# Two transformer blocks in float32 on one core: the modulation chunks of layer 0's attention moved from the odd to the even steps

### Which function is being tuned?

```python
def attend(q, k, v, scale):
    s = jnp.einsum("bqkgd,blkd->bkgql", q, k).astype(jnp.float32) * scale
    p = jax.nn.softmax(s, axis=-1).astype(v.dtype)
    return jnp.einsum("bkgql,blkd->bqkgd", p, v)

def layer(x, xc, silu_c, silu_cc, lp, rope_mla, rope_gqa, update_ctx):
    mod = (silu_c @ lp["w_mod"] + lp["b_mod"])[:, None, :]
    sh1, sc1, gt1, sh2, sc2, gt2 = jnp.split(mod, 6, axis=-1)
    modc = (silu_cc @ lp["w_mod"][:, :n_mod_c] + lp["b_mod"][:n_mod_c])[None, None, :]
    ...
    o_mla = blocked_attend(q_mla, ...)      # 8 heads, keys of context and sequence
    o_gqa = blocked_attend(q_gqa, ...)      # 8 heads
    ...
    oc_mla = attend(qc_mla, k_mla_c, v_mla_c, MLA_QK ** -0.5)   # context: its own keys alone
    oc_gqa = attend(qc_gqa, k_gqa_c, v_gqa_c, GQA_DIM ** -0.5)
```

### What was edited?

The list of the steps behind which a chunk is processed holds the even steps of each 16 in place of the odd ones. TensorE, ScalarE and VectorE all walk that list. The number of chunks, their order and their loads stay as they are. In even steps from 4 on the chunk's place is behind the products with the values and, in every fourth of them, behind four more transposes.

```diff
 MOD_STRIPS = 4
 MOD_ROWS = 32 * (MOD_STRIPS - 1) + 2
-MOD_FILLS = [16 * t + i for t in range(4) for i in range(1, 16, 2)]
+MOD_FILLS = [16 * t + i for t in range(4) for i in range(0, 16, 2)]
 FIRST_LOADS, OTHER_LOADS = 3, 35
```

### Where does the old version spend its time?

One profiled execution on the slowest core, in us unless ns is written; L12 is line 12 of the kernel. 1 busy time (PEld: TensorE's weight loads), 2 busy tenths in 40 slices (PEclk: granted clock), 3 DMA queues, 4 the chain that ended last, 5 costly groups with the idle time before them and its releaser, 6 DMA issues.

```text
span 2004.1 us, 31227 instructions
## 1 busy us (share of the span) xinstructions
PE 1885.0 (94%) x12063; PEld 1577.9 (79%) x12063; DVE 1163.5 (58%) x1802; ACT 933.8 (47%) x1427; POOL 197.0 (10%) x201
## 2 busy tenths in 40 slices
PE   5999999999998999999998889989998999899997
PEld 2875565788887888888774579989988888799996
DVE  3426566433446555523535555677744578789987
ACT  3327555333224333311437555455533656387682
POOL 4010001000011222210110000023301000100000
PEclk9999999999998999999998999989998999999999
DMA  9225678333332233232250037545556442544442
GB/s 303 96 78 168 195 226 264 96 94 94 89 105 85 87 102 98 90 115 95 93 160 6 1 96 188 183 133 182 192 177 222 127 127 86 167 148 147 139 138 104
DMA packets 262823, 265.36 MB, mean 132 GB/s; under 512 B 6310, under 2 KB 230928, under 8 KB 262720
## 3 DMA queue, kind: packets, MB, share of 16 engines
q1 hardware_dynamic: 257856, 249.32, 40.0%
q0 software_dynamic: 4416, 13.49, 2.1%
q10 hardware_dynamic: 448, 1.12, 0.2%
HBM read 262.81 MB, written 1.10 MB: 132 GB/s over the span
## 4 chain that ended last, share of the span: by engine, by line
PE 76%; DVE 12%; ACT 5%; DMA 3%; issue 2%; SPq 0%; DVEq 0%; ACTq 0%
PE bank L480 21%; PE bank L481 21%; PE bank L482 21%; PE bank L693 4%; DMA region<-in_w_mod 2%; DVE weights_fine L1838 2%; PE bank L710 2%; PE bank L474 2%; PE bank L538 2%; PE bank L527 2%; ACT weights_coarse L1137 2%; PE bank L700 1%; DVE region L2480 1%; DMA region<-in_w_in_ab 1%; DVE small L2163 1%
## 5 line engine op out<-in xcount | busy, mean ns | idle before, releaser
L1838 DVE TENSOR_TENSOR weights_fine<-region,weights_coarse 128x2048 fp32r<-128x2048 f32 (+2 forms) x181 | 417.8, 2308 | 366.2 <-ACT weights_coarse L1137 365.3
L1137 ACT CAST weights_coarse<-region 128x2048 fp32r<-128x2048 f32 (+3 forms) x185 | 354.9, 1918 | 338.4 <-PE bank L482 323.8
L480 PE MATMUL bank<-normed_coarse,weights_coarse 128*128 128x256 f32 (+1 forms) x1104 | 372.0, 337 | 12.3 <-issue 5.0
L481 PE MATMUL bank<-normed_fine,weights_coarse 128*128 128x256 f32 (+1 forms) x1104 | 371.3, 336 | 0.0
L482 PE MATMUL bank<-normed_coarse,weights_fine 128*128 128x256 f32 (+1 forms) x1104 | 371.1, 336 | 0.0
L480 PEld LDWEIGHTS bank<-normed_coarse,weights_coarse 128*128 128x128 f32 x1104 | 212.4, 192 | 34.0 <-issue 13.3
L482 PEld LDWEIGHTS bank<-normed_coarse,weights_fine 128*128 128x128 f32 x1104 | 212.3, 192 | 20.9
L481 PEld LDWEIGHTS bank<-normed_fine,weights_coarse 128*128 128x128 f32 x1104 | 212.4, 192 | 20.7
L480 PE MATMUL bank<-x_turned_coarse,weights_coarse 128*128 128x256 f32 x616 | 177.8, 289 | 8.7 <-DVE weights_fine L1838 4.2
L481 PE MATMUL bank<-x_turned_fine,weights_coarse 128*128 128x256 f32 x616 | 175.5, 285 | 0.0
L482 PE MATMUL bank<-x_turned_coarse,weights_fine 128*128 128x256 f32 x616 | 175.4, 285 | 0.0
(11 more groups left out here) (295 smaller groups left out, 3586.1 us busy)
## 6 DMA issues: line engine op xcount, KB each, us to landing
region<-in_w_mod SPq DMA_DIRECT2D x48, 1024.0 KB, 5.3
region<-in_w_up SPq DMA_DIRECT2D x44, 1024.0 KB, 5.1
region<-in_w_in_c SPq DMA_DIRECT2D x30, 1024.0 KB, 5.1
region<-in_w_in_ab SPq DMA_DIRECT2D x20, 1024.0 KB, 5.4
region<-in_w_in SPq DMA_DIRECT2D x32, 512.0 KB, 4.7
region<-in_w_down SPq DMA_DIRECT2D x16, 1024.0 KB, 5.0
region<-in_w_in SPq DMA_DIRECT2D x14, 1024.0 KB, 5.1
region<-in_w_in SPq DMA_DIRECT2D x16, 384.0 KB, 3.5
```

Of the source, the lines that this page charges most:

```text
L480: nc.tensor.matmul(o, sc, mc, start=first, stop=False)
L481: nc.tensor.matmul(o, sc, mf, start=False, stop=False)
L1137: nc.scalar.copy(w_co[:, p, 0:size], raw_w[:, s, 0:size]).then_inc(coarse_ready, 1)
L1838: nc.vector.tensor_tensor(w_fi[:, p, 0:size], raw_w[:, s, 0:size], w_co[:, p, 0:size].bitcast(F32), ALU.subtract).then_inc(fine_ready, 1)
```

### How long did it take before?

| | us |
|---|---|
| median of 3 runs | 2003.89 (2001.19 to 2007.61) |
| the profiled execution | 2005.95, span 2004.1 |
| TensorE matmuls busy | 1885.0 (94%) |
| TensorE weight loads busy (beside the matmuls) | 1577.9 (79%) |
| VectorE busy | 1163.5 (58%) |
| ScalarE busy | 933.8 (47%) |
| layer 0's attention | from about 199 to 343 |
| TensorE matmuls busy in 215 to 287 | 72.0 of 72 |
| granted TensorE clock in 215 to 345 | 1.00 (197 to 215: 0.91) |
| DMA share in 215 to 287; in 287 to 345 | 0.55 to 0.69; 0.89 to 0.94 |

### What did the forecast say?

The prediction took TensorE to bound layer 0's attention, its chunk covering the chain to ScalarE's copy. It summed 6.9 + 9.6 - 1.4 + 1 = 16 us and predicted 2020 us, range 2010 to 2027.

### Did it help?

New time over old: 1.0124, so slower.

The changed kernel takes 2029.11 us (median of 4 runs, 2026.51 to 2031.86) against 2005.11 us of the kernel before measured beside it. The ratio is 1.0124 (95% interval 1.0111 to 1.0138), so it is about 24 us slower.

What follows compares the result with a forecast made beforehand.

Steps and rivals of the forecast that it cites:

- TensorE bounds the attention: Layer 0's attention: TensorE alone sets the 5.16 us pair; the odd step's chunk covers the chain to ScalarE's copy.
- Forecast for 512 keys: Layer 0's attention, 512 keys: without the chunk's cover TensorE idles 0.49 us per pair, 6.9 us over some 14 pairs.
- TensorE's price of a chunk: Odd step of layer 0's attention: the modulation chunk takes 0.17 + 0.97 = 1.14 us of TensorE's time.
- Forecast for 256 keys: Layer 0's attention, 256 keys: TensorE reaches the products 0.60 us before the copy is ready, 9.6 us over 16 pairs.
- slower pairs hide the waits for chunk loads: Layer 0's attention: slower pairs also hide waits for chunk weights, taking 1.4 us off the loss.
- all of it is on the path that sets the end: After the attention, projection, Fourier and merge follow in order on TensorE, so the whole 16 us delays the end.
- the 1 us for first pair and tail: Layer 0's attention: the first pair and the tail add about 1 us to the loss.
- the strongest way to the other side: VectorE and ScalarE, without chunk copies between scores, shorten the chain by 0.5 to 0.6 us: about 2002 us; within 0.3% 0.07.

### Why the direction was right and the size too small

Main cause of the outcome: with the chunk moved behind the products with the values, TensorE waits in every pair of steps for ScalarE's copy of the turned softmax weights, because that copy stands in ScalarE's order behind the odd step's exponential. That is 0.69 us a pair with 512 keys and 0.85 us with 256, and 23.2 us in the view of waits. (A pair of steps runs from the start of one group of products with the values to the start of the next.) It is shown, not argued: with the chunk left in its new place and only the copy put ahead of the exponential in the odd steps, the kernel took 2004.65 us, ratio 0.9997 (0.9986 to 1.0009) to the kernel before, and the pairs fell from 5.80 to 5.11 us and from 4.24 to 3.39 us.

- Forecast: TensorE bounds the attention, and the chunk in the odd step covers the chain of score, maximum, exponential and copy. Right. With the chunk ahead of the products in the even step, where it covers that chain again, the kernel took 2001.46 us. Putting ScalarE's copy first in the kernel before, where the chain was covered, changed nothing (2003.82 us, ratio 0.9999).
- Forecast for 512 keys: 0.49 us a pair, 6.9 us in all. Mis-sized; the step that failed is TensorE's price of a chunk, put at 1.14 us. The prediction took layer 1's pair of 4.51 us, which has no chunk, and subtracted TensorE's share as 5.16 - 1.14 = 4.02 us, with 0.17 + 0.97 us for the chunk from the chain of waits. But a chunk costs TensorE more than its own pieces in that chain (of its first transposes, 0.33 us long in the timeline before, the chain shows 0.17): the pair without any wait is 5.11 us when the chunk lies behind the products, and there from the chunk's first transposes to the next score pass 243.42 - 242.12 = 1.30 us. Without the chunk that leaves 3.81 us, so layer 1 idles 0.70 us a pair, not 0.49. Layer 1's own timeline before says the same:

```profile
1102.49 1.13 PE L693 MATMUL bank<-region 96*128 96x512 f32 x2
...
1104.75 0.60 PE L700 MATMUL bank<-ident,region 128*128 128x128 f32 x4
...
1105.97 0.88 PE L710 MATMUL bank<-region 128*64 128x128 f32 x12 [0.62 <-ACT region L1411]
```

From the last transposes to the products pass 1105.97 - 1104.75 = 1.22 us, against 241.10 - 240.57 = 0.53 us in the kernel with the copy put first, where nothing holds them: 0.69 us. The changed kernel waits 5.80 - 5.11 = 0.69 us and pays 5.80 - 5.16 = 0.64 us net. From the first products with the values to the last ones with 512 keys it lost 87.37 - 77.03 = 10.34 us over 15 pairs (209.10 to 286.13 us before, 210.72 to 298.09 after), and 0.64 us before that; 6.9 was forecast. Some 2.1 us of the gap are 0.64 - 0.49 = 0.15 us a pair; the rest is one pair more than the 14 counted, and the two pairs at the change from 512 to 256 keys, which lost 1.07 and 0.80 us.

- Forecast for 256 keys: a slack of 0.54 us between copy and products, so 1.14 - 0.54 = 0.60 us a pair, 9.6 us, less 1.4 us of waits for chunk loads. The same term, too small in the same way: a pair lost 4.24 - 3.44 = 0.80 us. The pair before, with its next products at 311.86:

```profile
308.42 0.66 PE L710 MATMUL bank<-region 128*64 128x128 f32 x8
...
309.01 0.70 PE L693 MATMUL bank<-region 128*128 128x256 f32 x2
```

From the odd score to the products pass 311.86 - 309.01 = 2.85 us with the chunk between them, and 311.56 - 310.05 = 1.51 us in the kernel with the chunk behind the products and the copy put first: the chunk covered 1.34 us, not 1.14. Another 0.06 us is the time from the copy's end to the start of the products, 311.63 to 311.69 in the changed kernel, which the slack of 0.54 us left out. Net of the vanished chunk waits the stretch lost 67.29 - 56.13 = 11.16 us (286.13 to 342.26 us before, 298.09 to 365.38 after); 9.6 - 1.4 = 8.2 was forecast.

- Forecast: slower pairs hide the waits for chunk loads, 1.4 us. The number came out, 1.4 us before and none after, but not shown is that the slower pairs did it: the kernel before with only ScalarE's order changed had pairs as fast as before and no such wait in its trace either, and the one with the chunk ahead of the products had 1.9 us. These waits differ from trace to trace.
- Forecast: all of it is on the path that sets the end. Right: the attention is 22.15 us longer and the span 24.4 us. The other 2.25 us are not explained; 0.98 of them lie ahead of the first score. In the kernel before with only ScalarE's order changed the first score also came later, at 199.69 instead of 198.97, and the spans of single executions of the kernel before run from 1999.2 to 2008.3 us, so nothing ties this rest to the chunks' place.
- The sum was 16 us where the stage lost 22.15: 3.4 us are missing with 512 keys and 3.0 with 256, and the 1 us for first pair and tail was 0.35 too much. That put 2020 us, and the upper bound of 2027, under the 2029.11 measured.
- Forecast as the strongest way to the other side: with the chunk copies no longer between the scores, VectorE and ScalarE shorten the chain, about 2002 us. Did not happen: from the odd score to the products pass 245.94 - 242.46 = 3.48 us, and in layer 1 before, without any chunk, 1105.97 - 1102.49 = 3.48 us too.

### What carries over to other kernels?

Filler work in a software pipeline belongs on the producer's side of the consumer that waits: look for the chain that ends last at the consumer, and put the filler between the start of that chain and the consumer, not in the step that looks lighter or heavier. Before moving filler, look at what else stands in the order of the engine that makes the awaited data: here moving one copy ahead of an exponential made odd and even steps come out the same for the filler (2003.82 and 2004.65 us). To price what a filler's absence exposes, compare pairs of steps start to start with and without it, rather than adding up the filler's own pieces in the chain.

### What did the runs show of the hardware that was not expected?

The same score product takes a different time by what runs ahead of it. With 512 keys, from its start to the start of the transposes behind it pass 243.42 - 242.46 = 0.96 us behind a chunk, and 244.72 - 243.86 = 0.86 us behind transposes (behind the products with the values it is 0.96 us too: 1102.49 to 1103.45 in layer 1 before). The timeline of the weight loads in the changed kernel shows the difference: behind the chunk the load starts together with the product, after 0.44 us in which it waited for nothing that the profile shows; behind transposes it starts at 243.75, 0.11 us ahead of the product.

```profile
242.46 0.30 PEld L693 LDWEIGHTS bank<-region 128*128 128x128 f32 x2 [0.44 <-issue]
...
243.75 0.30 PEld L693 LDWEIGHTS bank<-region 96*128 96x128 f32 x2
```

The Trainium skill ("TensorE: Matmul & The Clock Gate", section "Step-by-step: what each phase is for") says that TensorE may pull a weight load ahead of running products under certain conditions. The trace agrees behind the transposes (0.11 us) and shows no such overlap behind the chunk (0.44 us idle); why not, no run here shows.

Order alone was therefore worth something: with the chunk behind the transposes and straight ahead of the products, the pair took 4.96 us instead of 5.16, and the kernel 0.9981 (0.9969 to 0.9992) of the time before. Two intervals of the pair make up the 0.20 us: the score that stood behind a chunk, 0.96 us, now stands behind transposes, 0.86 us; and the transposes that stood straight ahead of the products, 240.43 - 239.90 = 0.53 us from start to start before, now stand ahead of the chunk, 245.17 - 244.74 = 0.43 us. In both places the weight load that follows now starts about 0.10 us ahead of its product, where before it started together with it. That the load is the cause was not tested by itself.
